# A hybrid decoder layer on eight cores: the early stage reordered, its square sums folded on another engine, its V projection in wider matmuls

## The edit

The memory tokens and the norm weights come in one array (`gm`), in two transfers. The small arrays rel, seen and hot go through ScalarE's queue. The first half panel of w_mk comes in two quarters. `m_lo` no longer overwrites the tokens but has a place in the slot of w_cq, behind its 1 MB, and so no longer waits for the squares. Both folds of squares move from GpSimd to VectorE. w_mv is halved by rows where it was halved by columns, and V takes matmuls of 512 columns, half as many. TensorE does the two small products first, and the square sums and the spreading of the norm later. The queue issues the bias and panel 6 ahead of its wait for the sum over x; panel 5 comes behind that wait, then panel 7.

```diff
+GM = 32
 G_ATTN, G_MEM, G_Q, G_KV, G_MLP, G_END = np.cumsum([0, KD, KD, 2, 1, KD]).tolist()
...
         rows_sb, _ = sb("rows_sb", DIST)
-        mT_flat, mT_at = sb("mT", KD * M)
-        mT = mT_flat.rearrange("p (k n) -> p k n", k=KD)
+        gm, gm_at = sb("gm", GM + KD * M)
+        gains, mT_at = gm[:, 0:G_END], gm_at + 4 * GM
+        mT = gm[:, GM:].rearrange("p (k n) -> p k n", k=KD)
         x_lo = sb("x_lo", KD * S, x_at, F32R)[0].rearrange("p (k n) -> p k n", k=KD)
-        m_lo = sb("m_lo", KD * M, mT_at, F32R)[0].rearrange("p (k n) -> p k n", k=KD)
+        m_lo = sb("m_lo", KD * M, ring_at + 4 * (3 * PANEL + KD * QL), F32R)[0].rearrange("p (k n) -> p k n", k=KD)
         w_lo = [sb(f"w_lo{n}", HPANEL, ring_at + 4 * HPANEL * n, F32R)[0] for n in range(2 * SPLIT)]
...
         tab, _ = sb("tab", C_END)
-        gains, _ = sb("gains", G_END)
         rel, _ = sb("rel", HS)
...
         mem_in, x_in = [sem("mem_in0"), sem("mem_in1")], [sem("x_in0"), sem("x_in1")]
-        tab_in, gain_in, rel_in, late_in = sem("tab_in"), sem("gain_in"), sem("rel_in"), sem("late_in")
+        tab_in, quarter_in, rel_in, late_in = sem("tab_in"), sem("quarter_in"), sem("rel_in"), sem("late_in")
         ones_set = sem("ones_set")
...
-            for j in range(2):
-                sp.dma_start(mT[:, 4 * j:4 * j + 4, :], a["memT"][:, 4 * j:4 * j + 4, :]).then_inc(mem_in[j], 16)
-            load_half(0)
+            middle = GM + KD * M // 2
+            for j, at in enumerate((slice(0, middle), slice(middle, GM + KD * M))):
+                sp.dma_start(gm[:, at], a["gm"][:, at]).then_inc(mem_in[j], 16)
+
+            for j, landed in enumerate((half_in[0], quarter_in)):
+                at = slice(HPANEL // 2 * j, HPANEL // 2 * j + HPANEL // 2)
+                sp.dma_start(ring[:, at], a["w_mk"][0][:, at]).then_inc(landed, 16)
             load_half(1)
-            sp.dma_start(rel[0:BUCKETS + 1, :], a["rel"]).then_inc(rel_in, 16)
-            sp.dma_start(seen[0:1, :], a["seen"]).then_inc(rel_in, 16)
-            sp.dma_start(hot[0:BUCKETS + 1, :], a["hot"]).then_inc(rel_in, 16)
+            load_half(2)
             sp.dma_start(tab, a["tab"]).then_inc(tab_in, 16)
-            load_half(2)
             load_half(3)
...
             load(4)
-            sp.wait_ge(xss_ready, 1)
-            load(5)
             sp.wait_ge(rows_out, 16)
...
                              bass.AP(skew, RS * g * DIST, [[1, TOK], [DIST, RS], [1, KW]])).then_inc(bias_in, 16)
-            for n in range(6, len(PANELS) - 2):
-                if n == 8:
-                    sp.wait_ge(panel_used, SPLIT)
+            load(6)
+            sp.wait_ge(xss_ready, 1)
+            load(5)
+            load(7)
+            sp.wait_ge(panel_used, SPLIT)
+            for n in range(8, len(PANELS) - 2):
                 load(n)
...
-            def fold(sq, step):
-
-                for n, blocks in enumerate((4, 2, 1)):
-                    if n:
-                        pool.wait_ge(step, n)
-                    pool.tensor_tensor(sq[:, 0:blocks, :], sq[:, 0:blocks, :], sq[:, blocks:2 * blocks, :],
-                                       ALU.add).then_inc(step, 1)
-
-            pool.wait_ge(msq_done, 2)
-            fold(sq_m, madd_done)
             rsqrt(st["rs_m"], mrs_step)
-            pool.wait_ge(xsq_done, 4)
-            fold(sq_x, xadd_done)
             rsqrt(st["rs_x"], xrs_step)
...
             pe.wait_ge(ones_set, 2)
+            pe.wait_ge(rel_in, 48)
+            pe.matmul(bank(7), ones[0:1, :], seen[0:1, :], start=True, stop=True).then_inc(seen_ready, 1)
+            pe.matmul(bank(6, 0, DIST)[0:HS, :], rel[0:BUCKETS + 1, :], hot[0:BUCKETS + 1, :],
+                      start=True, stop=True).then_inc(rows_ready, 1)
+
             for n in range(2):
-                if n == 1:
-
-                    pe.wait_ge(rel_in, 48)
-                    pe.matmul(bank(7), ones[0:1, :], seen[0:1, :], start=True, stop=True).then_inc(seen_ready, 1)
-                    pe.matmul(bank(6, 0, DIST)[0:HS, :], rel[0:BUCKETS + 1, :], hot[0:BUCKETS + 1, :],
-                              start=True, stop=True).then_inc(rows_ready, 1)
-
-                    pe.wait_ge(madd_done, 3)
-                    square_sums(0, sq_m, 2).then_inc(mss_ready, 1)
                 for i in range(2):
...
                 last.then_inc([half_used, panel_used][n], 1)
-            pe.wait_ge(mrs_step, 2)
+
+            pe.wait_ge(madd_done, 3)
+            square_sums(0, sq_m, 2).then_inc(mss_ready, 1)
+
             pe.wait_ge(tab_in, 16)
-            for t in range(2):
-                last = spread(bank(0, P * t, P * t + P), st["rs_m"][:, t:t + 1], ident)
-            last.then_inc(mrs_spread, 1)
-
             for k in range(KD):
...
                 for t in range(2):
-                    if n == 3 and t == 1:
-                        pe.wait_ge(km_copied, 2)
-                        pe.wait_ge(xadd_done, 3)
-                        square_sums(3, sq_x, KT).then_inc(xss_ready, 1)
-                    for k in range(KD):
-                        w_h, w_l = split_half(n, k, KD) if t == 0 else [
-                            buf.rearrange("p (k n) -> p k n", k=KD)[:, k, :] for buf in (w_hi[n % 2], w_lo[n])]
-                        at = slice(P * t, P * t + P)
-                        if n == 2 and t == 1 and k == 0:
-                            pe.wait_ge(own_kept, 2)
-                        last = mm3(bank(4 + t, 256 * (n - 2), 256 * (n - 2) + 256), m_hi[:, k, at], m_lo[:, k, at],
-                                   w_h, w_l, k == 0, k == KD - 1)
+                    at = slice(P * t, P * t + P)
+                    if n == 2 and t == 1:
+                        pe.wait_ge(own_kept, 2)
+                    for k in range(4):
+                        w_h, w_l = split_half(n, k, 4) if t == 0 else [
+                            buf.rearrange("p (k n) -> p k n", k=4)[:, k, :] for buf in (w_hi[n % 2], w_lo[n])]
+                        kk = 4 * (n - 2) + k
+                        last = mm3(bank(4 + t), m_hi[:, kk, at], m_lo[:, kk, at], w_h, w_l, kk == 0, kk == KD - 1)
                 last.then_inc([half_used, panel_used][n - 2], 1)
+                if n == 2:
+                    pe.wait_ge(mrs_step, 2)
+                    for t in range(2):
+                        last = spread(bank(0, P * t, P * t + P), st["rs_m"][:, t:t + 1], ident)
+                    last.then_inc(mrs_spread, 1)
...
                     width = NKV if t < 2 else KVL + ROPE
-                    if n == 5 and t == 1:
+                    if n == 5 and t == 0:
+                        pe.wait_ge(km_copied, 2)
+                        pe.wait_ge(xadd_done, 3)
+                        square_sums(3, sq_x, KT).then_inc(xss_ready, 1)
+                    if n == 5 and t == 2:
                         pe.wait_ge(xrs_step, 2)
...
         def _(act):
-            act.dma_start(gains, a["gains"]).then_inc(gain_in, 16)
+            act.dma_start(rel[0:BUCKETS + 1, :], a["rel"]).then_inc(rel_in, 16)
+            act.dma_start(seen[0:1, :], a["seen"]).then_inc(rel_in, 16)
+            act.dma_start(hot[0:BUCKETS + 1, :], a["hot"]).then_inc(rel_in, 16)
...
                 for p in pieces:
+                    if n == 0 and p == 1:
+                        act.wait_ge(quarter_in, 16)
                     act.activation(w_hi[n % 2][:, width * p:width * p + width],
...
             act.activation(neg_half, ones[:, 0:1], ACT.Copy, scale=-0.5).then_inc(half_ready, 1)
-            act.wait_ge(gain_in, 16)
             for j in range(2):
                 act.wait_ge(mem_in[j], 16)
-
-                def square_m():
-                    act.activation(sq_m[:, 4 * j:4 * j + 4, :], mT[:, 4 * j:4 * j + 4, :], ACT.Square).then_inc(msq_done, 1)
-
-                if j == 0:
-                    square_m()
                 for k in range(4 * j, 4 * j + 4):
...
                                    scale=gains[:, G_MEM + k:G_MEM + k + 1]).then_inc(mhi_done, 1)
-                if j == 1:
-                    split_w(0, (0,))
-                    square_m()
-            split_w(0, (1,))
-            for n in range(1, 3):
-                split_w(n)
+                split_w(0, (j,))
+            split_w(1)
+            for j in range(2):
+                act.activation(sq_m[:, 4 * j:4 * j + 4, :], mT[:, 4 * j:4 * j + 4, :], ACT.Square).then_inc(msq_done, 1)
             act.wait_ge(rows_ready, 1)
...
             act.dma_start(skew.ap(), rows_sb[0:HS, :]).then_inc(rows_out, 16)
-            for j in range(4):
+            split_w(2)
+
+            def square_x(j):
+
                 act.wait_ge(x_in[j // 2], 16)
                 act.activation(sq_x[:, 2 * j:2 * j + 2, :], xT[:, 2 * j:2 * j + 2, :], ACT.Square).then_inc(xsq_done, 1)
+
+            square_x(0)
+            square_x(1)
             split_w(3)
+            square_x(2)
+            square_x(3)
             act.wait_ge(own_turned, 1)
...
+            def fold(sq, step):
+
```

(26 more changed lines are left out.)

## The computation

```python
h = rms_norm(x, attn_norm)
c_q, kv_a, q_s, k_s, v_s, q_m, gates = split(h @ w_in)
# A: latent attention, 8 heads, over all earlier tokens (k, v from kv_a)
# B: sliding window of 128, 8 heads on 2 kv heads, relative bias and sinks
# C: 4 heads on the memory tokens
mn = rms_norm(mem, mem_norm)
km, vm = split(mn @ w_mem_kv)          # 1024 x (512 | 512)
y = sum(sigmoid(gate_b) * (o_b @ w_o_b) for b in (A, B, C))
x = x + y @ w_out
x = x + square(relu(rms_norm(x, mlp_norm) @ w_up)) @ w_down   # 1024 x 4096 x 1024
return rms_norm(x, final_norm)
```

## Baseline

| | |
|---|---|
| time, median of 3 runs (lowest to highest) | 237.26 us (236.89 to 237.88) |
| span of the profiled execution, slowest core (2) | 241.6 us |
| spans of the 8 cores | 230.0 to 241.6 us |
| granted clock, median of die 0, of die 1 | 0.929, 0.993 |
| PE, DVE, ACT, POOL busy on core 2 | 89%, 28%, 23%, 10% of the span |
| read from HBM by core 2 | 72.95 MB |

### One profiled run, no edit

The page is one execution under the profiler, slowest core; times in us unless marked ns, Lnnn a source line. Parts: engine busy times, 40 slices in busy tenths (PEclk is TensorE's granted clock), DMA queues, the critical chain, the costliest instruction groups (busy, mean ns, idle before and its releaser), DMA issues.

```text
span 241.6 us, 2579 instructions; the slowest of 8 cores (230.0 to 241.6 us)
## 1 busy us (share of the span) xinstructions
PE 215.5 (89%) x1069; PEld 115.8 (48%) x1069; DVE 67.3 (28%) x122; ACT 55.7 (23%) x111; POOL 23.7 (10%) x18
## 2 busy tenths in 40 slices
PE   0034999999999999999999999999998999999991
PEld 0033899999963446444854443443223333333330
DVE  0269064993531117725430201020101001001001
ACT  2490185752231024312222120110000000000001
POOL 1043049704010000000000000000000000000000
PEclk9999979999999988888888888888888888888887
DMA  5999999459999999999999999999999999999501
GB/s 73 354 321 350 338 344 346 168 155 272 298 342 353 336 339 334 347 331 350 339 347 335 350 349 346 358 340 323 330 342 347 350 331 350 313 309 380 215 0 45
DMA packets 10597, 73.38 MB, mean 304 GB/s; under 512 B 1440, under 2 KB 2889, under 8 KB 4314
## 3 DMA queue, kind: packets, MB, share of 16 engines
q1 hardware_dynamic: 10282, 73.07, 89.4%
q10 hardware_dynamic: 304, 0.15, 0.2%
HBM read 72.95 MB, written 0.27 MB: 303 GB/s over the span
## 4 chain that ended last, share of the span: by engine, by line
PE 88%; DVE 4%; DMA 3%; ACT 3%; issue 0%; POOLq 0%; DVEq 0%
PE ps L435 47%; PE ps L454 6%; PE ps L456 6%; PE ps L455 6%; DMA gains<-gains 3%; PE ps L448 3%; DVE m_lo L1038 2%; PE ps L749 2%; PE ps L766 2%; ACT m_hi L875 1%; PE ps L815 1%; PE ps L735 1%; PE ps L630 1%; PE ps L699 1%; DVE w_lo L1024 1%; PE ps L568 1%
## 5 line engine op out<-in xcount | busy, mean ns | idle before, releaser
L435 PE MATMUL ps<-ring,h2T 128*64 128x512 f32 x128 | 34.8, 703 | 0.0
L435 PE MATMUL ps<-ring,own 128*64 128x512 f32 x128 | 33.3, 665 | 0.0
L454 PE MATMUL ps<-m_hi,w_hi 128*128 128x256 f32 x32 | 12.0, 374 | 19.2 <-DVE w_lo L1024 19.2
L435 PE MATMUL ps<-ring,uT 128*64 128x512 f32 x96 | 26.0, 701 | 0.7 <-ACT uT L998 0.7
L435 PEld LDWEIGHTS ps<-ring,h2T 128*64 128x64 f32 x128 | 10.2, 156 | 20.9 <-issue 20.9
L454 PEld LDWEIGHTS ps<-m_hi,w_hi 128*128 128x128 f32 x32 | 8.7, 273 | 19.5 <-issue 19.5
L435 PEld LDWEIGHTS ps<-ring,own 128*64 128x64 f32 x128 | 9.1, 148 | 17.4 <-issue 17.2
L400 POOL TENSOR_TENSOR rs<-rs,neg_half 128x1 f32<-128x1 f32 x2 | 1.1, 544 | 162.7 <-DVE rs L1013 162.7
L1262 DVE TENSOR_SCALAR u<-ps,rs 128x512 f32<-128x512 f32 x4 | 3.0, 751 | 48.7 <-PE ps L435 48.7
L1024 DVE TENSOR_TENSOR w_lo<-ring,w_hi 128x1024 fp32r<-128x1024 f32 (+1 forms) x12 | 15.5, 1334 | 2.1 <-ACT w_hi L859 2.1
L998 ACT ACTIVATE uT<-ps 128x512 f32<-128x512 f32 x4 | 2.4, 597 | 58.9 <-PE ps L815 58.9
(11 more groups left out here) (219 smaller groups left out, 296.0 us busy)
## 6 DMA issues: line engine op xcount, KB each, us to landing
ring<-w_up SPq DMA_DIRECT2D x16, 1024.0 KB, 14.7
ring<-w_gate SPq DMA_DIRECT2D x6, 2048.0 KB, 20.8
ring<-w_down SPq DMA_DIRECT2D x12, 1024.0 KB, 13.1
ring<-w_o SPq DMA_DIRECT2D x3, 2048.0 KB, 29.4
ring<-w_q SPq DMA_DIRECT2D x2, 2048.0 KB, 13.4
ring<-w_out SPq DMA_DIRECT2D x2, 2048.0 KB, 24.8
ring<-w_down SPq DMA_DIRECT2D x7, 512.0 KB, 20.2
ring<-w_mk SPq DMA_DIRECT2D x2, 1024.0 KB, 12.5
```

Source lines behind the costliest of these rows:

```text
L435: ins = pe.matmul(acc[TOK * half:TOK * half + TOK, :], act_of(k), w[:, k, HALF * half:HALF * half + HALF], start=first and k == 0, stop=la ...
L454: pe.matmul(dst, l_hi, r_hi, start=first, stop=False)
```

## Expected

The prediction took data preparation to gate TensorE early and DMA to bound the later stages, so only closing the load-stream hole counted: 237.3 - 4.6 = 232.7 us. It forecast 232.8 us, range 230.0 to 236.0.

## On the chip

The edit cost 2.0% of the run time.

| | the change | the kernel before | ratio, 95% interval |
|---|---|---|---|
| first comparison, median (lowest to highest) | 240.81 us (238.79 to 241.52) | 237.07 us (235.46 to 237.88) | 1.020 (1.015 to 1.024) |
| second comparison, later, same kernels | 237.29 us (235.81 to 238.14), 12 executions | 237.46 us (236.15 to 248.53), 17 executions | 0.999 (0.997 to 1.001) |

What follows compares the result with a forecast made beforehand.

Steps and rivals of the forecast that it cites:

- when the sum over x comes: Early stage: the sum over the squares of x comes no earlier than before, near 48 us.
- 6 us of queued traffic: Load queue: bias and panel 6 go ahead of the wait for x's squares, queuing about 6 us more traffic.
- the fold on VectorE: Fold of x on VectorE: about 4 us, following two more splits of weights.
- a stall of TensorE: Early stage: TensorE may stall some 3 us for the fold of x.
- The size of the hole: Load stream, 40 to 57 us: the hole lies on the path that sets the end, worth 4.6 us.
- TensorE's gain: Early stage: 7 to 9 us won on TensorE, 5 or so remaining at the end of the K/V projections.
- The m_lo operations: Early VectorE work: the four later ones took 5.27 us beside the GpSimd fold, the first four 1.68 us.
- bound by their loads in the late stages: Later stages: gated by DMA, with a share of 1.00 from 130 to 180 us on core 5.
- The rival that the prediction named: Sum past 55 us, w_q 1 load later, hole as wide, TensorE stalls: about 239 us; slower by over 0.5%: 0.05.

## Afterwards

### Why the prediction was wrong

**The measured outcome.** The first comparison has the change 2.0% slower (240.81 against 237.07 us; the medians alone give 1.6%). What made it slower is the lower granted clock of TensorE; at full clock the new order of work costs nothing. In those executions of the change, four or all eight cores had a mean clock of 0.85 to 0.87, and one of them was always the slowest. In the profiled one the four such cores took 236.65 us (median) and the four others 232.9 us, 3.75 us apart. The two medians differ by 3.74 us; that the figures match so closely is chance, since in the profiled execution of the kernel before the two cores at the low clock were 7.2 us behind the six others. The same kernel in the later comparison, with every core at 0.964 or more, took 237.29 against 237.46 us: ratio 0.999 (0.997 to 1.001). So the change is worth nothing, and costs nothing, at full clock.

The low clock lengthens the run because it turns late stages that wait for loads into stages that TensorE sets. Core 4 of the change was granted 0.81 from 80 to 170 us, which lies between the two levels of 1.2 and 2.4 GHz; from 130 us on it waited only 2.1 us for loads, where core 0 at 1.00 waited 13.5 us. From 140 to 170 us its loads in turn waited for it: a DMA share of 0.85. The Trainium skill ("TensorE: Matmul & The Clock Gate", Part 1) describes a peak-current limit that takes the whole die to 13/16 of the clock, 0.8125, once a third core of it runs dense matmuls. The figure agrees with the 0.81 of these rows. That it takes the whole die does not agree: here cores 2, 3, 4 and 5 had it and the other two of each die did not.

What stays open is whether the change makes the low clock more likely. For it speaks that the change had it in each of its four executions of the first comparison, in the profiled one from about 24 us on, and the kernel before, in its profiled one, on two cores and only from 80 to 95 us on (the clocks of its timed ones are not known). Against it speaks that in the later comparison none of 12 executions of the change had it, but two of 17 of the kernel before did, one of them with two cores at 0.82 to 0.84 and 248.53 us; and that variants whose TensorE starts as early ran at full clock in all of 16 executions. This is not settled, and neither is whether it depends on the chip.

**The step that failed: when the sum over x comes.** The prediction held that the sum, and with it the load of the second w_q panel, would come no earlier than before, near 48 us, and that 6 us of queued traffic would carry the load stream across. TensorE began the sum at 53.2 us and the load went out at 55.0 (core 0); the queued traffic was through before that, and the hole stood from 49.5 to 57 us with a share of 0.58, where before it stood from 40 to 49.5 us with 0.56 (core 5). By 80 us the undisturbed cores had loaded 24.2 MB on average with the change and 24.5 MB before. Nothing was gained because the stream was as late as it had been.

**Why the sum is late.** The prediction charged the fold on VectorE with 4 us and a stall of TensorE with 3; they took 4.28 and 2.6 us: those terms were right. It overlooked the other move in the same diff, the spreading of the memory norm from ahead of the V products to behind their first half. VectorE waits for it before it can scale K and start on the low parts of x: it idled 5.4 us, started its list at 37.1 us, and had it full, with the fold last, until 53.0 us. Moving only those two small matmuls back ahead of V, with all else as in the change, gave 234.28 us in the comparison where the change took 237.29, and 233.90 us in an earlier one, against 237.47 for the kernel before: 1.3% and 2.0% faster than the kernel before (intervals 0.9 to 1.6 and 1.4 to 2.6; the medians give 1.3% and 1.5%). That is the main cause of the missing gain. The hole closed (share 1.00 from 49.5 to 57 us), and the early stage ended, by the end of w_cq, at 59.8 us instead of 67.0.

A second move sets how early the sum can be. TensorE's own list had it ahead of V's last quarter, and has it behind the first half of w_kv. These are core 0 of the kernel before, and of the change with the spread moved forward:

```profile
44.76 0.95 PE L480 MATMUL ps<-ones,sq_x 128*128 128x2 f32 x8
```

```profile
49.45 1.02 PE L471 MATMUL ps<-ones,sq_x 128*128 128x2 f32 x8
```

Neither waits. So even without VectorE's delay the sum comes some 4 to 5 us later than before (medians of the undisturbed cores 45.0 and 49.1 us). With it at 47.7 to 51.4 us the load stream had no hole. With the fold back on GpSimd and the late spread kept, the fold was done at 40.7 us and TensorE began the sum at 52.2 us without waiting for it (core 0; 50.7 to 53.3 on all cores); a small hole stayed, TensorE of core 0 neither stalled for the sum nor lost its clock there, and the kernel took 235.35 us (0.989). Fold on GpSimd and early spread together gave 234.99 us, no more than the spread alone.

**The size of the hole.** The prediction took the whole hole, 4.6 us, as gain. With the kernel before and only its load queue reordered, the hole closed and 2.2 us were gained (235.31 against 237.47 us). Part comes back later: panel 8 waits for w_kv to be used, and the stream pauses there instead. The larger gain came with both the fuller queue and the earlier end of TensorE's early stage: with the spread moved forward, 25.4 MB were loaded by 80 us, 0.9 MB more than before, or 2.6 us at the 342 GB/s of the late loads, and 3.2 to 3.6 us were measured.

**TensorE's gain.** The prediction expected 7 to 9 us sooner in the first panels and some 5 left at the end of the K and V projections. The first held: both halves of K were done at 26.7 us, before at 35.1 (medians of the undisturbed cores), of which 1.6 us is the two small products, now ahead of K. The wider matmuls of V gained almost nothing: one of 512 columns follows the last after 0.23 us, one of 256 after 0.12. Then TensorE of core 0 waited 3.5 us for the tokens xT, idled 2.6 us for the fold, and ran at a granted clock of 0.56 from 54 to 60 us, the lower of its two levels (1.2 GHz) for much of it, after having been busy only 3.43 of the 6 us ahead. The end of w_cq came at 67.0 us, 1.1 us later than before (65.9; both medians of the undisturbed cores). Of the 5 us, none was left.

**What was right.** The m_lo operations fell from 5.27 to 1.67 us without GpSimd beside them, and cores at full clock are bound by their loads in the late stages. The rival that the prediction named, a sum so late that the w_q load goes out later than before, the hole stays as wide and TensorE stalls, is what happened (sum at 51.8 to 55.2 us over both comparisons); it was priced at 239 us and is 237.3 us at full clock. That the first comparison measured 240.81 us does not bear it out: the rest is the clock.

### What to carry to other kernels

When work is moved between engines, write out the receiving engine's list up to the point that the next wait needs, ask for each entry who releases it, and do the same for the engine that makes the release; here a pair of matmuls of well under a microsecond, placed 6 to 7 us later, undid the whole change. A hole in a load stream is worth less than its width, unless what frees the next buffers also comes sooner. And before a difference of 2% is explained by a schedule, put the granted clock of every core beside its span: two kernels are comparable only where these roughly agree.

### What the runs showed of the hardware that was not expected

- The granted clock of single pairs of cores fell to 0.81 for most of an execution while others on the same die stayed at 1.00. In two later comparisons, on chips 4 and 13, all 28 executions of the change and its variants had cores at 0.96 to 1.00 only, and two of 24 of the kernel before had lower ones. Between the two groups of cores in one execution it made 3.75 us of span, in another, of the kernel before, 7.2 us.
- An operation of VectorE on two tensors in SBUF took 3.64 us beside a GpSimd fold and 0.41 us without it, and four x_lo operations 5.80 instead of 2.74 us. The Trainium skill ("SBUF — State Buffer", section "SBUF: two separate sides") says that such an operation and a GpSimd operation take a shared pair of ports in turn, each for its whole length; these rows agree. It did not make VectorE's longer list a gain or a loss: with the early spread, the variant with the fold on VectorE took 233.90 us (0.980, and 0.987 when repeated), the one with it on GpSimd 234.99 (0.988).
